# Recurrent chunks: operands moved to the other partition half, 64x64 products issued in alternating pairs

## The edit

T, join, LT, a, r, v and Z stay where they were. X and TT of a head now live in the other partition half, and so does RHS: X is a crossed product; T's product reads the other half and is crossed; TT's is straight. A new product LX gives the turned triangle in the other half, where before it was taken from LT. Eight times in a step two products are issued matmul by matmul in turn, into two banks: L with LX, T with TT of levels 1 to 4, MV with RHS, TT5 with Vt, U with O. Level 2 moves from the end of a step to the start of the next. VectorE's and ScalarE's orders follow, and the samples' parts are spread as five a step from step 0 on (six a step from step 1 before). The core of the diff:

```diff
-        made += [("U", last), ("X3", A), ("G", B), ("T3", A), ("TT3", A), ("L", B), ("O", last), ("O2", last), ("X4", A), ("Z", last),
-                 ("Vt", B), ("T4", A), ("TT4", A), ("X1", B), ("BK", A), ("X5", A), ("T1", B), ("TT1", B), ("TT5", A),
-                 ("X2", B), ("MV", A), ("RHS", A), ("T2", B), ("TT2", B)]
+        made += [("U", last), ("O", last), ("T2", A), ("TT2", A), ("O2", last), ("G", B), ("X3", A), ("L", B), ("LX", B),
+                 ("T3", A), ("TT3", A), ("Z", last), ("BK", A), ("X4", A), ("X1", B), ("T4", A), ("TT4", A),
+                 ("T1", B), ("TT1", B), ("X5", A), ("MV", A), ("RHS", A), ("TT5", A), ("Vt", B), ("X2", B)]
...
             def join_product(n, level):
@@ -942,17 +937,46 @@
                     in_sbuf(pe, "L", n)
                 else:
                     in_sbuf(pe, f"T{level - 1}", n)
-                within(f"X{level}", n, chunk[n].join, chunk[n].T)
+                out, w = begin(f"X{level}", n), chunk[n]
+                for k in range(KT):
+                    for q in range(2):
+                        last = nc.tensor.matmul(out[half[1 - q], k, :], w.join[half[q], k, :], w.T[half[q], k, :],
+                                                start=True, stop=True)
+                done(last, f"X{level}", n)
             def inverse_products(n, level):
                 in_sbuf(pe, f"X{level}", n)
-                if level == 1:
-                    pe.wait_ge(start_ready, n + 1)
-                else:
-                    in_sbuf(pe, f"TT{level - 1}", n)
-                if level < 5:
-                    within(f"T{level}", n, chunk[n].TT, chunk[n].X)
-                within(f"TT{level}", n, chunk[n].X, chunk[n].TT)
+                in_sbuf(pe, "LX" if level == 1 else f"TT{level - 1}", n)
+                out, out_turned, w = begin(f"T{level}", n), begin(f"TT{level}", n), chunk[n]
+                for k in range(KT):
+                    for q in range(2):
+                        plain = nc.tensor.matmul(out[half[q], k, :], w.TT[half[1 - q], k, :], w.X[half[1 - q], k, :],
+                                                 start=True, stop=True)
+                        turned_one = nc.tensor.matmul(out_turned[half[1 - q], k, :], w.X[half[1 - q], k, :],
+                                                      w.TT[half[1 - q], k, :], start=True, stop=True)
+                done(plain, f"T{level}", n)
+                done(turned_one, f"TT{level}", n)
...
+            def last_inverse_and_values(A, B):
+                if A is not None:
+                    in_sbuf(pe, "X5", A)
+                    in_sbuf(pe, "TT4", A)
+                    out, w = begin("TT5", A), chunk[A]
+                if B is not None:
+                    out_values = begin("Vt", B)
+                for k in range(KT):
+                    for q in range(2):
+                        if A is not None:
+                            inverse = nc.tensor.matmul(out[half[1 - q], k, :], w.X[half[1 - q], k, :],
+                                                       w.TT[half[1 - q], k, :], start=True, stop=True)
+                        if B is not None:
+                            values = nc.tensor.matmul(out_values[half[1 - q], k, :], v[half[q], k, chunk[B].cols],
+                                                      unit[half[q], :], start=True, stop=True)
+                if A is not None:
+                    done(inverse, "TT5", A)
+                if B is not None:
+                    done(values, "Vt", B)
...
             def turned_scores(n):
-                out = begin("L", n)
+                out, out_other = begin("L", n), begin("LX", n)
                 for k in range(KT):
                     for q in range(2):
-                        last = nc.tensor.matmul(out[half[q], k, :], a[half[q], k, chunk[n].cols],
-                                                keys(k, n)[half[q], CH * q:CH * q + CH], start=True, stop=True)
-                last.then_inc(full[place["L", n][0]], 1)
+                        asked, held = a[half[q], k, chunk[n].cols], keys(k, n)[half[q], CH * q:CH * q + CH]
+                        own = nc.tensor.matmul(out[half[q], k, :], asked, held, start=True, stop=True)
+                        other = nc.tensor.matmul(out_other[half[1 - q], k, :], held, asked, start=True, stop=True)
+                done(own, "L", n)
+                done(other, "LX", n)
...
             def right_sides(n):
                 in_sbuf(pe, "G", n)
                 in_sbuf(pe, "Vt", n)
...
-                out, w = begin("MV", n), chunk[n]
+                pe.wait_ge(state_ready, n + 1)
+                out, out_state, w = begin("MV", n), begin("RHS", n), chunk[n]
                 for k in range(KT):
                     for q in range(2):
-                        last = nc.tensor.matmul(out[half[q], k, :], w.MT[half[1 - q], k, :], w.UV[q][half[1 - q], k, :],
+                        moved = nc.tensor.matmul(out[half[1 - q], k, :], w.MT[half[1 - q], k, :],
+                                                 w.UV[q][half[1 - q], k, :], start=True, stop=True)
+                        held = nc.tensor.matmul(out_state[half[1 - q], k, :], a[half[q], k, w.cols], Z[half[q], k, :],
                                                 start=True, stop=True)
-                last.then_inc(full[place["MV", n][0]], 1)
-                pe.wait_ge(state_ready, n + 1)
-                out = begin("RHS", n)
+                done(moved, "MV", n)
+                done(held, "RHS", n)
+            def solutions_and_outputs(n):
+                in_sbuf(pe, "TT5", n)
+                in_sbuf(pe, "RHS", n)
+                out, out_state, w = begin("U", n), begin("O", n), chunk[n]
                 for k in range(KT):
                     for q in range(2):
-                        last = nc.tensor.matmul(out[half[q], k, :], a[half[q], k, w.cols], Z[half[q], k, :],
+                        solved = nc.tensor.matmul(out[half[q], k, :], w.TT[half[1 - q], k, :], RHS[half[1 - q], k, :],
+                                                  start=True, stop=True)
+                        read = nc.tensor.matmul(out_state[half[q], k, :], Z[half[q], k, :], r[half[q], k, w.cols],
                                                 start=True, stop=True)
-                last.then_inc(full[place["RHS", n][0]], 1)
-
-            def solutions(n):
-                in_sbuf(pe, "TT5", n)
-                in_sbuf(pe, "RHS", n)
-                within("U", n, chunk[n].TT, RHS)
-
-            def outputs(n):
-                out, w = begin("O", n), chunk[n]
-                for k in range(KT):
-                    for q in range(2):
-                        last = nc.tensor.matmul(out[half[q], k, :], Z[half[q], k, :], r[half[q], k, w.cols],
-                                                start=True, stop=True)
-                last.then_inc(full[place["O", n][0]], 1)
+                done(solved, "U", n)
+                done(read, "O", n)
...
             for n in range(-1, NCH + 1):
                 A, B, before = 0 <= n < NCH, n + 1 < NCH, n >= 1
                 if before:
-                    solutions(n - 1)
+                    solutions_and_outputs(n - 1)
+                if A:
+                    inverse_products(n, 2)
+                if before:
+                    second_outputs(n - 1)
+                if B:
+                    all_scores(n + 1)
                 if A:
                     join_product(n, 3)
                 if B:
-                    all_scores(n + 1)
+                    turned_scores(n + 1)
                 if A:
                     inverse_products(n, 3)
-                if B:
-                    turned_scores(n + 1)
-                if before:
-                    outputs(n - 1)
-                if A:
-                    join_product(n, 4)
                 if before:
                     state_change(n - 1)
+                if A:
+                    turned_keys(n)
+                    join_product(n, 4)
                 if B:
-                    turned_values(n + 1)
+                    join_product(n + 1, 1)
                 if A:
                     inverse_products(n, 4)
                 if B:
-                    join_product(n + 1, 1)
-                if A:
-                    turned_keys(n)
-                    join_product(n, 5)
-                if B:
                     inverse_products(n + 1, 1)
                 if A:
-                    inverse_products(n, 5)
+                    join_product(n, 5)
+                    right_sides(n)
+                if A or B:
+                    last_inverse_and_values(n if A else None, n + 1 if B else None)
                 if B:
                     join_product(n + 1, 2)
-                if A:
-                    right_sides(n)
-                if B:
-                    inverse_products(n + 1, 2)
...
-                if A:
-                    copy("X3", n, chunk[n].X)
+                    copy("O", n - 1, r[:, :, chunk[n - 1].cols])
```

(72 more changed lines are left out.)

## The program it belongs to

```python
def step(S, inp):
    r_t, d_t, k_t, v_t, kk_t, a_t = inp
    sa = jnp.einsum('bhij,bhj->bhi', S, -kk_t)
    S = S * d_t[:, :, None, :] + sa[..., None] * (kk_t * a_t)[:, :, None, :] + v_t[..., None] * k_t[:, :, None, :]
    return S, jnp.einsum('bhij,bhj->bhi', S, r_t)
...
s_T, o = lax.scan(step, s0.astype(F32), (tm(r), tm(decay), tm(k), tm(v), tm(kk), tm(a)))
```

## Where the time went without the edit

| | before |
|---|---|
| time, median of 3 | 2282.06 us (2278.75 to 2282.56) |
| the profiled execution: its time | 2282.88 us |
| its span | 2281.1 us |
| mean granted TensorE clock | 0.942 |
| TensorE busy, whole span | 2072.9 us (91%) |
| VectorE busy, whole span | 895.4 us (39%) |
| stretch 278 to 486 us (the chunks): TensorE / VectorE / ScalarE / GpSimd busy | 198.98 / 149.15 / 65.48 / 60.31 us |

### Its profile

The page is one execution under the profiler, slowest core; times in us unless marked ns, Lnnn a source line. Parts: engine busy times, 40 slices in busy tenths (PEclk is TensorE's granted clock), DMA queues, the critical chain, the costliest instruction groups (busy, mean ns, idle before and its releaser), DMA issues. The chain is left out here.

```text
span 2281.1 us, 39356 instructions
## 1 busy us (share of the span) xinstructions
PE 2072.9 (91%) x15893; PEld 1311.7 (58%) x15893; DVE 895.4 (39%) x1958; ACT 560.0 (25%) x1228; POOL 560.9 (25%) x500
## 2 busy tenths in 40 slices
PE   6999899988969999699979989999997696999994
PEld 5778789966633333388856655555554474333333
DVE  7156368833222222322258863334323304112225
ACT  3232123330211111010015653444442102111110
POOL 0024023320023233121116554424400002233320
PEclk8999999998979999889989999999997797999996
DMA  4222221012649999242311015543537444899952
GB/s 122 80 71 65 69 123 41 23 47 71 241 172 395 370 376 388 110 116 65 113 42 35 6 53 198 189 153 106 187 120 230 139 149 158 324 390 364 394 212 118
DMA packets 176274, 377.59 MB, mean 166 GB/s; under 512 B 44981, under 2 KB 109045, under 8 KB 150094
## 3 DMA queue, kind: packets, MB, share of 16 engines
q1 hardware_dynamic: 135326, 314.76, 37.6%
q0 software_dynamic: 37888, 50.70, 6.8%
q10 hardware_dynamic: 2880, 9.62, 1.1%
HBM read 467.30 MB, written 47.88 MB: 226 GB/s over the span
## 5 line engine op out<-in xcount | busy, mean ns | idle before, releaser
L1677 PE MATMUL banks<-slots,work 128*64 128x512 f32 x1536 | 344.1, 601 | 0.5 <-DMA slots<-in_moe_wup,overflow_weight_rows 0.5
L2948 PE MATMUL banks<-slots 128*128 128x508 f32 x512 | 241.0, 598 | 1.6 <-ACT slots L3046 1.6
L1677 PEld LDWEIGHTS banks<-slots,work 128*64 128x64 f32 x1536 | 106.9, 138 | 204.1 <-issue 202.2
L1703 PE MATMUL banks<-slots,work 128*64 128x512 f32 x768 | 175.3, 598 | 3.6 <-DVE work L1964 3.6
L2703 POOL DMA_INDIRECT slots<-in_cache_kv,work x128 | 129.8, 1014 | 181.5 <-PE banks L2880 144.9
L565 PE MATMUL banks<-slots,work 128*128 128x260 f32 x768 | 173.8, 385 | 0.0
L565 PEld LDWEIGHTS banks<-slots,work 128*128 128x128 f32 x768 | 144.5, 190 | 28.0 <-issue 6.6
L3046 ACT COPY slots<-banks 64x256 f32<-64x256 f32 x316 | 115.6, 366 | 173.1 <-PE banks L2880 170.3
L1954 DVE SCALAR_TENSOR_TENSOR work<-banks,job_lists,work 128x256 f32<-128x256 f32 x48 | 32.2, 671 | 312.0 <-ACT work L1763 312.0
L2121 PE MATMUL banks<-slots,work 128*128 128x260 f32 x640 | 146.9, 389 | 2.5 <-POOL work L2103 2.5
L1763 ACT ACTIVATE work<-banks,job_lists 128x256 f32<-128x256 f32 x48 | 22.8, 475 | 466.3 <-PE banks L1677 466.3
(11 more groups left out here) (525 smaller groups left out, 3134.3 us busy)
## 6 DMA issues: line engine op xcount, KB each, us to landing
slots<-in_moe_wgate SPq DMA_DIRECT2D x32, 2048.0 KB
slots<-in_moe_wup SPq DMA_DIRECT2D x32, 2048.0 KB
slots<-in_moe_wdown SPq DMA_DIRECT2D x32, 2048.0 KB
slots<-in_cache_kv SPq DMA_DIRECT2D x128, 256.0 KB, 3.2
slots<-expert_result_rows SPq DMA_DIRECT2D x8, 1024.0 KB, 9.0
slots<-o_sample_win SPq DMA_DIRECT2D x8, 1024.0 KB, 9.7
o_sample_win<-in_cache_win SPq DMA_DIRECT2D x1, 8176.0 KB
work<-in_w_kv SPq DMA_DIRECT2D x12, 512.0 KB, 3.8
```

The costliest lines, as they stand in the source:

```text
L1677: last = mm(c.bank[v][SEAT * j:SEAT * j + SEAT, :], xt[v][:, k, SEAT * j:SEAT * j + SEAT], weights.gate_up_of[2 * s + j][:, k], start=(k = ...
L1703: last = mm(c.bank[5 + a][SEAT * j:SEAT * j + SEAT, :], ht[v][:, f, SEAT * j:SEAT * j + SEAT], weights.down_of[2 * s + j][:, f, 512 * a:51 ...
L2948: last = mm(H[v][:, 0:KVH * NCMP_S], s.w1[:, v, j, :], s.xt[v][:, :, j % 8, j // 8:j // 8 + NCMP_S], start=(j == 0), stop=(j == 15))
```

## Forecast, written ahead of the run

TensorE was taken as the limit before, VectorE after, at 22.4 us a step. Six full steps give 13 us, first and last chunks and final pair about 4: 17 us saved, 2265 us, between 2252 and 2276.

## On the chip

The kernel now needs 0.89% more time.

The changed kernel takes 2300.44 us, median of four runs (2296.58 to 2307.24), where the kernel before takes 2281.09 (2278.75 to 2282.56): ratio 1.0089, 95% interval 1.0061 to 1.0117. It is slower by some 19 us; faster by 17 had been forecast. The profiled execution took 2296.58 us and is the fastest of the four, so its trace shows 13.7 of the 19 us: its span is 2294.8 us, against 2281.1 in the profile of the kernel before.

The account below looks back on a forecast made before the run.

Parts of the forecast that it names:

- TensorE is the limit before: Mid-stage window of the kernel before: TensorE busy for all 25.00 us, VectorE for 21.73.
- A matmul every 15 ns in a pair: In paired products on four column tiles, TensorE can start a matmul every 15 ns or less, against 28 ns before.
- So each pair saves 0.9 us, and TensorE's work falls from 24.6 to about 18.5 us a step: Paired products: about 1.0 us instead of 1.9; seven pairs save 0.9 us each, TensorE's work falls by 6 us a step.
- L with LX only hides the added product: Pair of L and the new product LX: it saves nothing, unlike the seven pairs at 0.9 us each.
- VectorE becomes the limit, with 20.2 us of work and 2.2 us of waits, so 22.4 us a step: Each step after the change: VectorE's 21.4 us less a 1.23 us sample part, plus waits at its start; 2.2 us saved.
- The way to the other side: Alternated matmuls still every 28 ns, LX adding 0.93 us in eight steps: 2289 us; slower by over 0.2% had chance 0.09.

## Review

### Why the prediction was wrong

The main cause of the measured outcome is that TensorE, which had no idle time in a middle step before, now waits for VectorE in every one, and that issuing products in turn gives nothing back that could pay for it. In the changed kernel the waits for VectorE before three products (X5 in L943, MV with RHS in L1014, Z in L1048) come to 22.6 us (where, for whom: us in total, times, longest):

```profile
PE banks L943 <- DVE work L1180: 8.0, 5, 2.2
PE banks L1014 <- DVE work L1180: 8.0, 6, 1.6
PE banks L1048 <- DVE work L1192: 6.6, 6, 1.2
...
263.83:503.20 239.37, 181.39 (x6456) 169.19 (x6456) 163.22 (x212) 68.18 (x112) 63.81 (x44) 0.94 0.16 59
```

The last row is all of its chunks: 239.4 us for 225.1 before, with TensorE busy for 30 us less (181.4 for 211.6) and idle for 44.6 us more (58.0 for 13.4). What isn't a wait for VectorE in that is mostly waits for instructions. With VectorE's parts of the samples' recurrence cut to a sixteenth of their elements it took 2283.4 us, 17 us less and only 3.7 above the kernel before; the same cut changed nothing in the kernel before.

Four kernels with the changed layout and the added product LX show that neither the new order nor the alternation decides: new order with products in turn (the change) 2300.4 us, new order without 2298.1, old order in turn 2297.1, old order without 2300.4. All lie 17 to 20 us above the kernel before, and they differ from one another by no more than their runs do. What the four share is the layout with LX. In the old order its cost is read from the trace: the wait of Z for LX's bank. In the new order the waits are mostly at other places, and which part of them comes from LX, from the moved halves or from the order of the engines isn't shown, as no kernel had the layout without LX. That both orders come to the same sum may be partly chance.

**TensorE is the limit before.** Right. It was busy for all 24.81 us of a step, and VectorE's sample parts cut to a sixteenth changed nothing there (ratio 0.9995).

**A matmul every 15 ns in a pair.** Right inside a pair: four start every 0.06 us. The Trainium skill states, in "TensorEngine Tiling (Array Packing)", under Key Properties, that different tiles can execute weight loads and matmuls in parallel; this trace agrees.

**So each pair saves 0.9 us, and TensorE's work falls from 24.6 to about 18.5 us a step.** This is the first step that failed. A burst of 32 matmuls at 15 ns was carried over to a stage of thousands. In bare TensorE work of 2048 records, products in turn took 58.2 us and straight ones 59.9: 28.4 and 29.2 ns a record. TensorE was busy for only 33.5 us in turn, and every 128 records it waited 1.4 to 1.9 us with nothing to wait for but its next instructions. Such a block takes 3.45 to 4.01 us though the array is busy for 2.1 us of it, and straight products need 128 x 29 ns = 3.7 us for it. So the kernel before already ran close to the rate at which instructions come: its 768 records need an estimated 22.2 us of the 24.81 (768 / 128 x 3.7). With LX a step has 800 records, an estimated 23.1 us at least. The changed kernel's step is 27.1 us, so this floor alone doesn't set it; it takes away most of what the pairs were to gain. TensorE's busy time did fall, to 21.0 us in a step of 27.10, but without products in turn it was 24.7 us and the step as long (27.03).

**L with LX only hides the added product.** Wrong for the same reason: the 32 added records take their share of the supply. At 29 ns a record that is 0.93 us in each of eight steps, an estimate of 7.4 us.

**VectorE becomes the limit, with 20.2 us of work and 2.2 us of waits, so 22.4 us a step.** That VectorE comes onto the path was right. The sum was not, and this is the second and larger step that failed: it gave the forecast its 22.4 us, where the instructions alone would have allowed 23.1 and 27.2 were measured. Both terms were too small. The work is 21.5 us a step: one sample part less, but several operations longer than in the kernel before while GpSimd works on SBUF at the same time. Rows of VectorE and GpSimd in the changed kernel:

```profile
386.59 2.97 POOL L1134 TENSOR_TENSOR work<-work,small 128x512 f32<-128x512 f32 x2 [4.95 <-PE banks L943]
386.96 1.46 DVE L1201 TENSOR_TENSOR z_state<-z_state,small 128x512 f32<-128x512 f32 x1
388.34 2.30 DVE L1212 TENSOR_TENSOR slots<-slots,keep 128x1024 f32<-128x1024 f32 x1
390.56 0.67 DVE L1180 TENSOR_TENSOR work<-work,banks 128x512 f32<-128x512 f32 x1
```

The scaling of the state took 1.46 us (0.69 before), the sample part 2.30 (1.23 before), and the sum T4 behind them, for which TensorE's X5 waits, started at 390.56 us though its product had been issued by 388.2. The kernel before had such stretched operations at other places, where TensorE did not wait for them: the last operation that builds the starting TT took 1.61 us there, and 0.69 in the changed kernel.

The waits were taken as 2.2 us, about the length of the scores G plus an eviction. They are 27.2 - 21.5 = 5.7 us, because they go in a circle: VectorE takes things in a fixed order, TensorE can't begin a product before the one four places earlier is out of its bank, and VectorE then waits for that product:

```profile
401.99 0.69 DVE L1180 TENSOR_TENSOR work<-work,banks 128x512 f32<-128x512 f32 x1 [2.96 <-PE banks L953]
402.60 1.28 DVE L1180 TENSOR_TENSOR slots<-slots,banks 128x512 f32<-128x512 f32 x2
405.09 0.69 DVE L1174 TENSOR_TENSOR work<-banks,small 64x512 f32<-64x512 f32 x1 [1.22 <-PE banks L985]
```

VectorE waits 2.96 us for the pair of level 2, which itself lost 1.50 us to a wait for its instructions in its middle, and 1.22 for the scores; then TensorE waits 1.24 us for VectorE before Z. In the same step it waits 2.01 and 1.36 us more for VectorE. The Trainium skill says on the same page, under PSUM Bottleneck, that tiling speeds up TensorE but not the eviction of PSUM; this trace agrees, with VectorE's work in a middle step at 21.4 to 21.6 us where it was 21.8.

**LX and the banks.** The forecast had no term for them. In the old order without products in turn, Z stands four places behind LX and waits 2.05 us in each middle step until VectorE has used LX's bank. Six such waits are 12.3 us. The chunks of that kernel are 17.5 us longer than before in its trace: 14.4 us of added idle time, most of it these waits, and 3.1 us of added busy time, less than LX's 7.4 us alone. How much of the loss a bank of its own for LX would give back wasn't tried.

**The way to the other side.** It was named as matmuls still following every 28 ns, with nothing hidden: 2289 us. Over a stage of bare TensorE work that is what happens; it lacked the waits for VectorE and was 11 us short.

**The clock.** The granted clock of the changed kernel's five middle steps is 0.88 to 1.00, with TensorE idle for 5.6 to 7.5 us of each; in the kernel before, without idle time, it was 1.00. It costs in single steps. In the slowest one, 29.62 us at 0.88, the scores took 3.43 us for 2.06, at 0.57, near the lower of the two levels (1.2 of 2.4 GHz), after a stretch in which TensorE was busy for 1.42 of 3.40 us:

```profile
455.00:458.40 3.40, 1.42 (x32) 1.27 (x32) 1.21 (x2) 0.73 (x2) 0.00 (x0) 0.94 0.23 92
458.47:461.90 3.43, 3.43 (x36) 3.31 (x36) 0.69 (x1) 0.00 (x0) 0.00 (x0) 0.57 0.02 5
```

It is not the main cause, as the new order without products in turn has 1.00 in four of its five middle steps, and these take 26.4 to 28.1 us. The changed kernel's slowest execution, 2307.24 us, is also the one with the lowest mean clock, 0.927 (the profiled one 0.937); how much of the 5 us between the profiled execution and the median goes with it is open.

### What to carry to other kernels

Before concurrency in the array is priced, look at how fast an engine gets its instructions: a long run of small matmuls, each with its own weight load, went no faster than one record in 28 ns here, though the array could start one every 15 ns, and a rate read from 32 instructions didn't hold for 2000. Issuing them in another order doesn't lift that limit; whether fewer and larger instructions would wasn't tried. When work leaves the limiting engine, the next one's waits have to be priced, not only its work: here they were 5.7 us of a step for a forecast 2.2. And in a rotation of few buffers a product that is added can cost by its work and by the place that it takes: ask who frees that place, and how late in its own order.

### What the runs showed of the hardware

- TensorE gets its instructions in packets of 256 (8192 added instructions, 32 added packets, 0.53 MB). With the other engines idle one packet's worth, 128 matmul records and 128 weight loads, took 3.45 to 4.01 us, mostly 3.7, and TensorE stood still until the next came: 15 waits and 15 packets in the stage of products in turn.
- Matmul records of 64x64 in f32 in all four quarters of the array, issued in turn, start every 15 ns until the packet is used up. In two quarters they start every 29 ns, and the stage of 2048 such records has no wait for instructions in it.
- Such a wait appears as "issue", inside a group of instructions that waits for no semaphore. Its distance from the one before tells it from other waits: 128 matmul records each time in bare TensorE work, and about 126, or a multiple, in the middle steps of the changed kernel.
- Operations of VectorE on SBUF alone were stretched while GpSimd worked on SBUF: 1.46 us for 0.69, and 2.30 for 1.22.
